# Stick-breaking attention: the next-but-one unit's scores issued ahead of half a mixing row on TensorE

## The chip, the cores and the metric

The kernel runs on one core of one Trainium2 chip. The metric is device time in microseconds (us): 1007.18 us is the median of three runs before the change (1006.9 to 1008.14). The profile and the trace are of one further execution. Engines are named as in the profile: PE is TensorE (PEld its weight loads), ACT is ScalarE, DVE is VectorE, POOL is GpSimd, SP is the engine that starts most DMAs.

## The reference

One encoder layer on x of 1024 tokens by 1024 columns, all in float32. A first sub-layer normalises x, projects it and splits the columns among three groups: A, stick-breaking attention (4 heads of 64); B, a gated recurrent block (width 512); C, sliding-window attention with sinks (4 query heads). Each group's output is normalised with its own gain, the three are laid side by side and go through one output projection, whose result is normalised and added to x. A second sub-layer is a multilayer perceptron with squared ReLU. The part that matters here is group A:

```python
z = einsum('bhqd,bhkd->bhqk', q_block, k) * scale
log_beta = log_sigmoid(z)
log_1m = where(before, log_sigmoid(-z), 0.0)
tail = cumsum(log_1m, reverse=True) - log_1m
w = where(before, exp(log_beta + tail), 0.0)
out = einsum('bhqk,bhkd->bhqd', w, v)
```

For each query t the weight of key s < t is sigmoid(z_ts) times the product of sigmoid(-z_tj) over the keys j between s and t.

## The kernel before, in words

Each engine has one program, written out by hand in one order; semaphores hold an instruction back until what it needs has been counted. Each engine works its own queue off in order. Nothing plans the order at run time, so the order of the calls in the source is the order on the engine.

Group A is worked in 16 units (`UNITS`, L420). A unit is one pair of heads and one block of 128 queries; it has two heads, numbered 2u and 2u+1 for unit u, and 128 to 1024 keys, because the attention is causal. `UNITS` runs the blocks in the order 7, 6, 5, 4, 0, 1, 2, 3 for the first pair and 4, 5, 6, 7, 3, 2, 1, 0 for the second. The steps of a head go over four engines:

- PE computes the scores of both heads of a unit into the four banks 0 to 3 (`scores`, L990).
- ACT reads the scores of a head twice: sigmoid of the negative (`left_weights`, L1391, into `sb_r`) and sigmoid (`own_weights`, L1398, into `sb_w`).
- POOL zeroes what is not before the query in the last 128 keys (L741). DVE runs the product scan from the right over `sb_r` (L2019) and multiplies it into `sb_w` (L2025).
- PE transposes the weights in blocks of 128 (`head_turn`, L941) into two banks by turns, ACT copies them out (`turned_copies`, L1414), and PE multiplies them with the values (`weighted`, L1015).

The units overlap: while unit u is being turned, the scores of unit u+2 are made. They go into the banks that unit u+1 has used, so `scores(u + 2)` waits until ACT has read both heads of unit u+1 (the semaphores `left_ready` and `beta_ready`). For unit 8 (`SPREAD_UNIT`) it also waits for a variance that DVE reads out of two of these banks (L1786, L1790).

As filling, PE works in 12 of the 16 units (`FILL_UNITS`: 0 to 3 and 6 to 13) on one row of the output projection of group B: 128 tokens by 512 columns, four contraction steps of three matmuls each (`recurrent_out`, through `token_major` and `three_passes`, L770, L772, L774). The row is cut into two halves of six matmuls. ACT evicts the row from its bank, bank 7, at the start of the next unit (`recurrent_row`, L1362).

In unit u the order on ACT is: the row of unit u-1, both sigmoids of head 2u+3, the copies of head 2u; then the first sigmoid of head 2u+4, the copies of head 2u+1, the second sigmoid of head 2u+4. Some units carry a further piece of work on ACT, such as a rounding of output weights (L1189) or a square (L1468). In unit 0 PE also has a last product of the window attention (`window_out`, L971).

After the units PE goes on with the other rows of the output projection, and then with the perceptron, which has most of the span.

Of the kernel before, what the change touches and what calls it, by code (L numbers as in the profile page):

```python
# [92 lines left out]
def encoder_layer(nc, x, w_in, lru_wa, lru_wx, swa_sinks, w_out, g_post_mix, w_ff_in,  # L93
# [4 lines left out]
    with ExitStack() as ctx:  # L98
# [327 lines left out]
        def keys(n):  # L426
            return P * (UNITS[n // 2][1] + 1)
# [3 lines left out]
        def pieces(n):  # L431
            return -(-keys(n) // BANK)
# [4 lines left out]
        def piece(n, c=0):  # L437
            return 8 + sum(pieces(m) for m in range(n)) + c
# [11 lines left out]
        FILL_UNITS = (0, 1, 2, 3, 6, 7, 8, 9, 10, 11, 12, 13)  # L450
# [8 lines left out]
        def row_of(u):  # L459
            return WINDOW_ROWS + FILL_UNITS.index(u)  # L460

        def bank_out(n):

            return 7 if n < N_EARLY else 4 + (n - N_EARLY + 3) % 4
# [302 lines left out]
        def _(pe):  # L767
# [70 lines left out]
            def token_major(slot, a_hi, a_lo, s, ks, bank, first=0, last=OUT_K - 1):  # L838

                whi, wlo = w_slot(w_hi, slot, "out"), w_slot(w_lo, slot, "out")  # L840
                for k in ks:
                    toks = slice(P * s, P * (s + 1))
                    mm = three_passes(ps[:, bank, :],
                                      (a_hi[:, k, toks], a_lo[:, k, toks]),
                                      (whi[:, k, :], wlo[:, k, :]), k == first, k == last)
                return mm
# [25 lines left out]
            def square_turns(grp, squares):  # L872

                pe.wait_ge(sq_summed, grp + 1)
                for i in range(TOK):
                    mm = nc.tensor.transpose(ps[:, SQUARE_BANKS[grp][i // 4], P * (i % 4):P * (i % 4 + 1)],
                                             squares[:, P * i:P * (i + 1)], ident[:, :])
                mm.then_inc(grp_sum, 1)
# [59 lines left out]
            def turn(i, c, n_blocks):  # L938

                for b in range(n_blocks):  # L940
                    mm = nc.tensor.transpose(ps[:, piece_bank(i), P * b:P * (b + 1)],  # L941
                                             c[:, P * b:P * (b + 1)], ident[:, :])
                mm.then_inc(turned_ready, 1)
# [13 lines left out]
            def window_out(part, half):  # L957
                n = 2 * part + half
                pe.wait_ge(turned_copied, win_piece(2 * part + 1, half) + 1)
                if n == 0:  # L960
                    pe.wait_ge(cv_shifted, 3)
                    pe.wait_ge(turned_copied, 4)
                else:
                    pe.wait_ge(win_copied, n)
                for j in range(4):
                    i, e = divmod(4 * n + j, 2)
                    v = cvtok if e else cvshift
                    at_chunk = slice(P * (4 * half + j), P * (4 * half + j + 1))
                    for kv in range(2):
                        rows = slice(HEAD * kv, HEAD * (kv + 1))  # L970
                        mm = nc.tensor.matmul(ps[rows, 6, P * j:P * (j + 1)], v[:, i, rows],  # L971
                                              turned_slot(2 * part + kv)[:, at_chunk],
                                              start=True, stop=True)
                mm.then_inc(win_out, 1)

            def scores(u):

                p, t = UNITS[u]
                if u == 0:
                    pe.wait_ge(proj_copied, 4 * N_IN)  # L980
                else:
                    pe.wait_ge(left_ready, 2 * u)
                    pe.wait_ge(beta_ready, 2 * u)
                    if u == SPREAD_UNIT:
                        pe.wait_ge(grp_var, 2)
                for c in range(pieces(2 * u)):
                    cols = slice(BANK * c, min(BANK * (c + 1), keys(2 * u)))
                    for a in range(2):
                        rows = slice(HEAD * a, HEAD * (a + 1))
                        mm = nc.tensor.matmul(ps[:, 2 * a + c, 0:cols.stop - cols.start],  # L990
                                              sq_t[p][rows, P * t:P * (t + 1)],
                                              sk_t[p][rows, cols], start=True, stop=True)
                mm.then_inc(z_ready, 1)

            def head_turn(n):
                pe.wait_ge(w_ready, n + 1)
                for c in range(pieces(n)):
                    i = piece(n, c)
                    pe.wait_ge(turned_copied, i - 1)
                    stop = min(BANK * (c + 1), keys(n))  # L1000
                    turn(i, sb_w[:, n % 4, BANK * c:stop], (stop - BANK * c) // P)

            def weighted(u):

                p, t = UNITS[u]
                if u == 0:
                    pe.wait_ge(proj_copied, 4 * N_IN)
                pe.wait_ge(turned_copied, piece(2 * u + 2))
                if u == 0:
                    pe.wait_ge(win_copied, 4)  # L1010
                elif u % CHAIN == 0:
                    pe.wait_ge(o_copied, u // CHAIN)
                for j in range(t + 1):
                    for a in range(2):
                        mm = nc.tensor.matmul(  # L1015
                            ps[HEAD * a:HEAD * (a + 1), 6, P * (t % 4):P * (t % 4 + 1)],
                            vtok[:, j, P * p + HEAD * a:P * p + HEAD * (a + 1)],
                            turned_slot(2 * u + a + 4)[:, P * j:P * (j + 1)],
                            start=j == 0, stop=j == t, skip_group_check=True)
                mm.then_inc(pv_done, 1)  # L1020

            def recurrent_out(n, ks=range(OUT_K)):

                g, s = divmod(n, TOK)
                if s == 0 and ks[0] == 0:
                    pe.wait_ge(w_lo_ready, 2 * (N_IN + g + 1))
                if ks[0]:
                    pass
                elif n == 0:
                    pe.wait_ge(mix_lo, 4)  # L1030
                    pe.wait_ge(turned_copied, 4)
                elif n < N_EARLY:
                    pe.wait_ge(row_copied, n)
                elif n == N_EARLY:
                    pe.wait_ge(row_copied, N_EARLY)
                else:
                    pe.wait_ge(turned_copied, piece(HEADS))
                mm = token_major((N_IN + g) % 2, f_hi, f_lo, s, ks, bank_out(n))
                if ks[-1] == OUT_K - 1:
                    mm.then_inc(y_ready, 1)  # L1040
# [13 lines left out]
            for u in range(len(UNITS)):  # L1054
                head_turn(2 * u)
                if u:
                    weighted(u - 1)
                if u in FILL_UNITS:
                    recurrent_out(row_of(u), range(2))
                if u == 0:  # L1060
                    window_out(1, 1)
                if u + 2 < len(UNITS):
                    scores(u + 2)
                head_turn(2 * u + 1)
                if u in FILL_UNITS:
                    recurrent_out(row_of(u), range(2, OUT_K))
                if u == SUM_UNIT:
                    square_turns(1, win_sq[:, 0, :])
# [1364 lines left out]
```

## Time and profile before

| | |
|---|---|
| median of three runs | 1007.18 us |
| the profiled execution | 1007.89 us |
| its span, from the first to the last instruction | 1006.2 us |
| PE busy | 994.9 us, 99% of the span |
| DVE busy | 779.9 us, 78% |
| ACT busy | 574.8 us, 57% |
| POOL busy | 88.7 us, 9% |

The span is shorter than the execution's time by what lies ahead of the first and behind the last instruction. Busy time counts the instructions of an engine as they overlap in time, and the ends of matmuls are modelled, so an engine that is shown busy is not always at its peak. In the timeline the durations of neighbours on one engine can overlap; the time between two starts is what one instruction holds the next one up by.

### The profile page before, as it was taken

How to read it: one execution, taken by the hardware profiler on the slowest of the kernel's cores; microseconds unless marked ns; L12 is line 12 of the kernel's file. 1: busy time of each engine (PE TensorE's matmuls, PEld its weight loads, DVE VectorE, ACT ScalarE, POOL GpSimd, SP SyncE). 2: the span in 40 equal slices, each digit the busy share in tenths (PEclk: the TensorE clock that was granted, in tenths of full speed). 3: DMA queues.
4: the chain of work that ended last, by engine and by line, in shares of the span. 5: the costliest groups of instructions: out<-in, count | busy, mean ns of one | idle time of the engine just before them, and what ended most of it. 6: DMA issues, size and time to landing. Idle time of an engine off the chain costs nothing.

```text
span 1006.2 us, 12246 instructions
## 1 busy us (share of the span) xinstructions
PE 994.9 (99%) x4874; PEld 809.1 (80%) x4874; DVE 779.9 (78%) x727; ACT 574.8 (57%) x749; POOL 88.7 (9%) x93
## 2 busy tenths in 40 slices
PE   9999999999999999999999999999999999999997
PEld 7878777887767788888888888888888888888885
DVE  6338759897795789878767778888777887777998
ACT  7434542787876457768545656433656333647346
POOL 4023203001221230000000000000000000000000
PEclk9999999999999999999999999999999999999999
DMA  9421111200101743040040031031031031035004
GB/s 337 143 87 43 42 42 43 84 2 1 43 1 43 272 168 105 1 144 24 1 134 33 1 128 41 1 126 42 1 126 42 1 126 42 1 126 209 1 1 167
DMA packets 38532, 74.81 MB, mean 74 GB/s; under 512 B 3404, under 2 KB 12108, under 8 KB 38476
## 3 DMA queue, kind: packets, MB, share of 16 engines
q1 hardware_dynamic: 38332, 74.00, 21.4%
q8 instruction: 39, 0.64, 0.3%
q14 instruction: 17, 0.14, 0.0%
q10 hardware_dynamic: 144, 0.03, 0.0%
HBM read 65.44 MB, written 8.58 MB: 74 GB/s over the span
## 4 chain that ended last, share of the span: by engine, by line
PE 90%; DVE 5%; ACT 2%; issue 1%; DMA 1%; POOL 0%; SPq 0%; DVEq 0%; ACTq 0%
PE ps L770 27%; PE ps L774 27%; PE ps L772 27%; PE ps L941 2%; PE ps L784 2%; PE ps L990 2%; PE ps L1015 2%; PE ps L867 1%; DMA xt<-in_x_turned 1%; PE ps L1088 1%; DVE m_row L1963 0%; DVE out_gained L2255 0%; DVE work L1961 0%; PE ps L971 0%; DVE y L2340 0%
## 5 line engine op out<-in xcount | busy, mean ns | idle before, releaser
L770 PE MATMUL ps<-a_op,b_op 128*128 128x512 f32 x448 | 175.4, 391 | 0.7 <-DVE a_op L2129 0.7
L774 PE MATMUL ps<-a_op,b_op 128*128 128x512 f32 x448 | 174.4, 389 | 0.0
L772 PE MATMUL ps<-a_op,b_op 128*128 128x512 f32 x448 | 174.3, 389 | 0.0
L770 PE MATMUL ps<-b_op,a_op 128*128 128x512 f32 x448 | 174.3, 389 | 0.0
L772 PE MATMUL ps<-b_op,a_op 128*128 128x512 f32 x448 | 174.3, 389 | 0.0
L774 PE MATMUL ps<-b_op,a_op 128*128 128x512 f32 x448 | 174.3, 389 | 0.0
L1565 ACT CAST a_op<-f 128x1024 fp32r<-128x1024 f32 x56 | 58.7, 1048 | 112.2 <-PE ps L774 82.5
L2140 DVE TENSOR_TENSOR b_op<-wq,b_op 128x1024 fp32r<-128x1024 f32 x96 | 117.0, 1219 | 0.0
L2129 DVE TENSOR_TENSOR a_op<-f,a_op 128x1024 fp32r<-128x1024 f32 x56 | 68.5, 1223 | 50.0 <-ACT a_op L1565 50.0
L1573 ACT CAST b_op<-wq 128x1024 fp32r<-128x1024 f32 x96 | 100.7, 1049 | 0.0
L770 PEld LDWEIGHTS ps<-a_op,b_op 128*128 128x128 f32 x448 | 84.1, 188 | 18.3 <-DVE a_op L2129 1.1
L774 PEld LDWEIGHTS ps<-a_op,b_op 128*128 128x128 f32 x448 | 84.1, 188 | 17.6
L774 PEld LDWEIGHTS ps<-b_op,a_op 128*128 128x128 f32 x448 | 84.1, 188 | 17.5
L772 PEld LDWEIGHTS ps<-b_op,a_op 128*128 128x128 f32 x448 | 84.1, 188 | 17.5
L770 PEld LDWEIGHTS ps<-b_op,a_op 128*128 128x128 f32 x448 | 84.1, 188 | 17.4
L772 PEld LDWEIGHTS ps<-a_op,b_op 128*128 128x128 f32 x448 | 84.1, 188 | 16.9
L770 PE MATMUL ps<-act_hi,w_hi 128*128 128x512 f32 x224 | 87.7, 392 | 0.0
L772 PE MATMUL ps<-act_lo,w_hi 128*128 128x512 f32 x224 | 87.2, 389 | 0.0
L774 PE MATMUL ps<-act_hi,w_lo 128*128 128x512 f32 x224 | 87.1, 389 | 0.0
L1565 ACT CAST a_op<-ut 128x1024 fp32r<-128x1024 f32 x32 | 33.7, 1052 | 83.9 <-PE ps L774 83.9
L2129 DVE TENSOR_TENSOR a_op<-ut,a_op 128x1024 fp32r<-128x1024 f32 x32 | 39.2, 1224 | 30.5 <-ACT a_op L1565 30.5
L2199 DVE TENSOR_TENSOR y<-y,ps 128x1024 f32<-128x1024 f32 x46 | 54.1, 1214 | 0.1
(228 smaller groups left out, 1739.4 us busy)
## 6 DMA issues: line engine op xcount, KB each, us to landing
wq<-in_w_ff_in SPq DMA_DIRECT2D x16, 1024.0 KB, 5.4
wq<-in_w_ff_out SPq DMA_DIRECT2D x16, 1024.0 KB, 5.1
stage<-in_w_in SPq DMA_DIRECT2D x16, 512.0 KB, 4.6
y<-in_x SPq DMA_DIRECT2D x4, 1024.0 KB, 13.2
h_spill<-y SPq DMA_DIRECT2D x8, 512.0 KB, 2.9
h_back<-h_spill SPq DMA_DIRECT2D x2, 2048.0 KB, 11.9
out<-y SPq DMA_DIRECT2D x8, 512.0 KB, 2.7
stage<-in_w_out SPq DMA_DIRECT2D x6, 512.0 KB, 3.4
```

The lines of the kernel that those rows point to most:

```text
L770: nc.tensor.matmul(dst, stat[0], mov[0], start=first, stop=False, skip_group_check=chained)
L772: nc.tensor.matmul(dst, stat[0], mov[1], start=False, stop=False, skip_group_check=chained)
L774: return nc.tensor.matmul(dst, stat[1], mov[0], start=False, stop=last, skip_group_check=chained)
L784: mm = nc.tensor.matmul(ps[:, proj_bank(0, n, half), :], w[:, k, P * n:P * (n + 1)], act[:, k, toks], start=first, stop=last, skip_group_c ...
L941: mm = nc.tensor.transpose(ps[:, piece_bank(i), P * b:P * (b + 1)], c[:, P * b:P * (b + 1)], ident[:, :])
L990: mm = nc.tensor.matmul(ps[:, 2 * a + c, 0:cols.stop - cols.start], sq_t[p][rows, P * t:P * (t + 1)], sk_t[p][rows, cols], start=True, sto ...
L1015: mm = nc.tensor.matmul(ps[HEAD * a:HEAD * (a + 1), 6, P * (t % 4):P * (t % 4 + 1)], vtok[:, j, P * p + HEAD * a:P * p + HEAD * (a + 1)], ...
L1565: nc.scalar.copy(a_slot(half)[:, 0], src).then_inc(a_hi_ready, 1)
L1573: nc.scalar.copy(b_slot(half)[:, 0], src).then_inc(b_hi_ready, 1)
L2129: nc.vector.tensor_tensor(slot[:, 1], a_source(*divmod(n, PRODUCTS), kk), slot[:, 0].bitcast(F32), ALU.subtract)\
L2140: nc.vector.tensor_tensor(slot[:, 1], src, slot[:, 0].bitcast(F32), ALU.subtract).then_inc(b_lo_ready, 1)
L2199: nc.vector.tensor_tensor(dst, dst, ps[:, bank:bank + 2, :], ALU.add)\
```

## The change

In every unit the call of `scores(u + 2)` is moved ahead of the first half of the mixing row. In unit 0 the window product keeps its place ahead of the scores, and so comes ahead of the half row too. The second half of the row stays behind the transposes of the unit's second head. No instruction, wait or buffer is changed.

```diff
                 head_turn(2 * u)
                 if u:
                     weighted(u - 1)
-                if u in FILL_UNITS:
-                    recurrent_out(row_of(u), range(2))
                 if u == 0:
                     window_out(1, 1)
                 if u + 2 < len(UNITS):
                     scores(u + 2)
+                if u in FILL_UNITS:
+                    recurrent_out(row_of(u), range(2))
                 head_turn(2 * u + 1)
                 if u in FILL_UNITS:
                     recurrent_out(row_of(u), range(2, OUT_K))
```

## Rows read from the trace of the kernel before

**Rows 1.** The page: busy time of the engines; the chain that ended last, by engine.

```profile
PE 994.9 (99%) x4874; PEld 809.1 (80%) x4874; DVE 779.9 (78%) x727; ACT 574.8 (57%) x749; POOL 88.7 (9%) x93
...
PE 90%; DVE 5%; ACT 2%; issue 1%; DMA 1%; POOL 0%; SPq 0%; DVEq 0%; ACTq 0%
```

**Rows 2.** Busy time by stretch: start:end length, engines in order, granted clock, DMA.

```profile
236.50:327.10 90.60, 89.80 (x683) 65.00 (x681) 67.33 (x68) 68.53 (x132) 20.96 (x30) 1.00 0.09 24
327.10:1000.00 672.90, 670.91 (x2986) 552.89 (x2985) 545.43 (x472) 373.93 (x412) 19.27 (x8) 1.00 0.21 74
```

**Rows 3.** Who waited for whom, 236 to 327 us: total, times, longest.

```profile
ACT sb_r L1391 <- PE ps L990: 17.0, 14, 2.6
...
PEld ps L941 <- DVE sb_w L2025: 0.3, 1, 0.3
PE ps L990 <- ACT sb_w L1398: 0.3, 1, 0.3
```

**Rows 4.** Timeline of PE in unit 9: start, duration, what.

```profile
289.27 0.39 PE L774 MATMUL ps<-w_hi,f_lo 128*128 128x512 f32 x1
289.50 0.82 PE L941 MATMUL ps<-ident,sb_w 128*128 128x128 f32 x6
...
291.50 0.50 PE L770 MATMUL ps<-w_hi,f_hi 128*128 128x512 f32 x1
...
292.76 0.40 PE L774 MATMUL ps<-w_hi,f_lo 128*128 128x512 f32 x1
293.09 1.99 PE L990 MATMUL ps<-y 64*128 64x512 f32 x8
295.01 0.87 PE L941 MATMUL ps<-ident,sb_w 128*128 128x128 f32 x6
```

**Rows 5.** Timeline of ACT from the end of unit 8 into unit 9.

```profile
287.64 0.92 ACT L1391 ACTIVATE sb_r<-ps 128x896 f32<-128x896 f32 x1 [1.64 <-PE ps L990]
288.45 0.75 ACT L1414 COPY work<-ps 128x512 f32<-128x512 f32 x2
289.07 0.95 ACT L1398 ACTIVATE sb_w<-ps 128x896 f32<-128x896 f32 x1
289.88 0.71 ACT L1362 ACTIVATE y_early<-ps,rstd 128x512 f32<-128x512 f32 x1
290.45 0.95 ACT L1391 ACTIVATE sb_r<-ps 128x896 f32<-128x896 f32 x1
291.25 0.96 ACT L1398 ACTIVATE sb_w<-ps 128x896 f32<-128x896 f32 x1
```

**Rows 6.** Timeline of unit 5: a sigmoid and the scores that waited for it.

```profile
268.30 0.52 ACT L1398 ACTIVATE sb_w<-ps 128x384 f32<-128x384 f32 x1
...
268.96 1.13 PE L990 MATMUL ps<-y 64*128 64x512 f32 x4 [0.27 <-ACT sb_w L1398]
```

**Rows 7.** Timeline of unit 10: the last sigmoid, the start of the half row.

```profile
299.18 1.07 ACT L1398 ACTIVATE sb_w<-ps 128x1024 f32<-128x1024 f32 x1
...
299.43 0.50 PE L770 MATMUL ps<-w_hi,f_hi 128*128 128x512 f32 x1
```

**Rows 8.** Timeline of unit 6: the start of the half row, the variance.

```profile
271.63 0.50 PE L770 MATMUL ps<-w_hi,f_hi 128*128 128x512 f32 x1
...
272.84 0.17 DVE L1790 TENSOR_SCALAR var<-var 128x8 f32<-128x8 f32 x1
```

**Rows 9.** Timeline of unit 0: half row, last sigmoid, window product, scores.

```profile
237.38 0.48 PE L770 MATMUL ps<-w_hi,f_hi 128*128 128x512 f32 x1
...
237.94 0.93 ACT L1398 ACTIVATE sb_w<-ps 128x896 f32<-128x896 f32 x1
...
238.96 0.32 PE L971 MATMUL ps<-rs_row,cvshift 128*64 128x128 f32 x1
...
239.98 1.56 PE L990 MATMUL ps<-y 64*128 64x512 f32 x8
```

**Rows 10.** Timeline of unit 13: the last sigmoid, the start of the half row.

```profile
319.25 0.39 ACT L1398 ACTIVATE sb_w<-ps 128x256 f32<-128x256 f32 x1
...
319.64 0.50 PE L770 MATMUL ps<-w_hi,f_hi 128*128 128x512 f32 x1
```

## The prediction

> **What bounds the kernel now.** First the busy shares and the chain of waits: PE is busy for 99% of the span and carries 90% of the chain that ended last [rows 1]. Then the stretch that the change touches, the sixteen units of the stick-breaking attention, 236.5 to 327.1 us: PE is busy 89.80 of 90.60 us, ACT 68.53, DVE 67.33, at a granted clock of 1.00, the level of 2.4 GHz. In the 672.90 us that follow up to 1000, PE is busy for 670.91 [rows 2]. So nothing later has room to take up a delay: a wait that PE gets in a unit moves all behind it. Third, who waits in the stretch: ACT waits 17.0 us in 14 places for the scores (L990); PE waits for ACT at the scores 0.3 us, in one place [rows 3]. ACT has slack, PE has none.
>
> The reader is to see in unit 9 how both engines go round. PE: transposes of the first head at 289.50 (L941), the values' products (L1015), half a mixing row from 291.50 (L770 to L774), the scores two units on at 293.09 (L990), transposes of the second head at 295.01, the other half row, next unit [rows 4]. ACT: it begins a unit with the eviction of the row that PE has just ended (L1362, 289.88), then takes the two sigmoids of the next unit's second head (L1391, L1398, the last from 291.25 to 292.21), then the copies of the transposes [rows 5]. The scores are allowed only when that last sigmoid has read its banks.
>
> **The change, part by part.** No instruction is added or removed, and no DMA is moved: the scores' four to eight matmul records per unit go ahead of the six matmuls of a half row, in 12 units (0 to 3 and 6 to 13; the other four have no row to pass, and the last two no scores). The only queue in which anything is passed is PE's; SP's, POOL's and DVE's orders stay.
>
> *The wait that it uncovers.* Before, the half row lay between the values' products and the scores, 1.59 us in unit 9 (291.50 to 293.09) [rows 4], and the last sigmoid ended under it. Now PE comes to the scores at 291.50 and the sigmoid ends at 292.21. From the end of that sigmoid to the scores where they already wait takes 0.14 us: 268.30 + 0.52 = 268.82, scores at 268.96 [rows 6]. So in unit 9 they start at 292.35 and PE stands for 0.85 us. Behind them in PE's queue stand the half row, the second head's transposes and all the rest, and ACT's copies and next row eviction wait for those, so the loss is not made up.
>
> The same subtraction, (end of the last sigmoid + 0.14) less the start of the half row, is made in each of the 12 units; the first, the largest of these and the last stand in the rows. Unit 0 has a window product in place of the values' products: PE could begin the scores at 237.38 + 0.11 (the switch, as ahead of L1015) + 1.02 (238.96 to 239.98) = 238.51, the sigmoid ends at 238.87: 0.50 [rows 9]. Unit 2 0.54, unit 7 0.89, unit 8 0.77, unit 9 0.85, unit 10 0.96 (sigmoid to 300.25, half row at 299.43) [rows 7], unit 11 0.94, unit 13 0.14 [rows 10]. Units 1, 3 and 12 have 0.30, 0.41 and 0.64 us to spare and lose nothing. Unit 6 is another case: its scores also wait for a variance that DVE ends at 273.01 (L1790), later than the sigmoid; with the same 0.14 that is 1.52 after 271.63 [rows 8]. Sum: 0.50 + 0.54 + 1.52 + 0.89 + 0.77 + 0.85 + 0.96 + 0.94 + 0.14 = 7.11 us.
>
> *What ACT gives back.* Before, the copies of a second head's transposes stood behind a sigmoid that waited for the late scores (287.64, copies only from 288.45) [rows 5]. With early scores that sigmoid is done and the copies start when the first four transposes are there, some 0.3 us earlier. This helps only where ACT's row eviction was late: in unit 9 PE's row ended at 289.66 (289.27 + 0.39) [rows 4] and its eviction began at 289.88 instead of 289.70, so 0.18. The same reading gives 0.38 in unit 10; in units 2 and 11 a square and a weight rounding also stand in ACT's way (evictions 0.74 and 1.55 us late), and only the earlier start of the copies comes back, 0.12 each. In units 7, 8 and 13 ACT came to the eviction no later than PE's row, and there is nothing to give. Sum 0.80 us; bounds: nothing, and 2.85 if all lateness went. I take 0.80, since the copies' own start is set by PE's transposes.
>
> *The switches on PE.* Between kinds of matmul PE loses a little. Transposes after scores: 295.01 - 293.09 = 1.92 us for eight records of 0.213 (512 columns at the full clock), 0.21 lost. Scores after a row: 0.33 instead of 0.23, 0.10 lost [rows 4]. A row after the values' products: also 0.10; transposes after a row: nothing (289.27 to 289.50) [rows 4]. Before, a unit pays 0.10 + 0.10 + 0.21. After, it pays scores after products 0.10 (in the waiting units part of the wait), a row after scores, and nothing for transposes after the row. A row directly after scores is not in the trace: its bounds are 0 (the best switch shown) and 0.31 (the worst shown and the slow first matmul of a row after another kind). I take 0.21, the nearest row, since what follows scores always paid it. That saves 0.10 a unit, 1.2 us in twelve; bounds 0 and 3.7.
>
> The sum: 7.11 - 0.80 - 1.2 = +5.1 us. Against the profiled execution, 1007.89 us (span 1006.2 and 1.7 around it), this makes 1013.0; that execution is 0.7 above the median of the runs shown, 1007.18, from which the forecast is 1012.3 us.
>
> What comes earlier, the sigmoid of the next unit's first head and DVE's scan behind it, has hardly anyone waiting: PE's waits for DVE's products in the whole stretch are 0.3 us, in one place [rows 3].
>
> **The rivals.** *The sigmoids move up with the scores.* Then the scores would find their banks free, the 7.11 us would be gone and the saved switches alone would stay: 1006.0 us, faster, though by less than 0.2%, the least that a measurement of this kernel can tell from no change. For it: ACT waits 17.0 us for scores, so it has the time [rows 3]. Against it: the row's eviction stands ahead of the two sigmoids in ACT's queue and begins within 0.2 us or so of the end of PE's row in most units [rows 4, 5]; the pair that matters reads scores that lay ready a unit earlier. It decides from 0.85 us of earlier start in unit 9.
>
> *Switches are worth far more than I take.* If all three old ones and the slow first matmul behind them (0.51 a unit) went, 6.1 us would be saved: +0.2 us, 1007.4. To come within 0.2% they must save 0.36 a unit. Against it: two switches between kinds stay in the new order.
>
> *PE's clock falls.* Nine waits of 0.1 to 1.5 us now break what was dense work. If the clock fell to 1.2 GHz in one unit, its 5.7 us (90.6 over 16) would cost as much again: 1018 us, and with all the eight units from 6 to 13 some 1058. Against it: PE stood still ahead of the scores of unit 5 [rows 6], and the granted clock of the whole stretch is 1.00 [rows 2]. The Trainium skill (TensorE: Matmul & The Clock Gate, section "A second HAM failure mode: psum-queue depth-cycling") says that frequent small idles between groups of matmuls can make the clock swing between half and full rate. By that rule this rival would be the outcome; in the trace of before the waits of units 4 to 6 left the clock at 1.00, so it does not bear the rule out, though its waits are shorter.
>
> **How the numbers follow.** Forecast 0.89; sigmoids moving up 0.02; switches 0.05; clock 0.04. The low end takes a free row-after-scores switch, 2.5 us better: +2.6, 1009.8. The high end takes no give-back and no saved switch: +7.1, 1014.3. I give 1009.8 to 1014.3. Faster by over 0.2%: 0.02, from the tails of the first two rivals; within 0.2%: 0.05, the rest of them; slower: 0.93, forecast and clock.
>
> **What would show it.** Right: waits of PE L990 for ACT's L1398 in units 0, 2, 7 to 11, nothing in 1, 3 and 12, and one of some 1.5 us in unit 6 that ends with DVE's L1790; PE's idle time in the stretch up from 0.8 to some 6 us and the stretch some 5 us longer, all behind it as long as before; ACT's wait for L990 far smaller and its wait for L941 larger; second head's transposes right behind the row without a gap. Wrong: scores at the place of the old half row without a wait, a stretch as long as before, or a granted clock below 1.00 in it.

## The result, and the profile after

The changed kernel takes 1013.66 us (median of five runs, 1012.3 to 1013.82), the kernel before beside it 1006.9 (1006.67 to 1008.14): a ratio of 1.0061 [1.005, 1.0071], slower by 0.6%, 6.8 us between the medians. The forecast was 1012.3. The profiled execution is the one of 1013.66, with a span of 1011.9 us.

The page of the kernel after: busy time of the engines, and the chain that ended last, by engine [rows 1].

```profile
PE 995.5 (98%) x4874; PEld 812.1 (80%) x4874; DVE 779.8 (77%) x727; ACT 575.9 (57%) x749; POOL 85.4 (8%) x93
...
PE 88%; DVE 5%; ACT 4%; issue 2%; POOL 0%; DVEq 0%; ACTq 0%
```

The same matmuls fill nearly the same time, and ACT's share of the chain has gone from 2% to 4%: PE now waits for ACT in places where it did not. The stretches of the kernel after show where (start:end length, then PE, PEld, DVE, ACT, POOL with counts, granted clock, DMA), to be held against [rows 2]; the last is a part of the first, in unit 6:

```profile
236.50:332.80 96.30, 89.53 (x675) 66.73 (x675) 66.82 (x67) 68.27 (x131) 17.68 (x30) 0.98 0.08 23
332.80:1005.70 672.90, 670.93 (x2985) 553.00 (x2985) 545.48 (x472) 374.39 (x412) 19.28 (x8) 1.00 0.21 74
272.70:276.30 3.60, 3.52 (x12) 2.38 (x13) 3.53 (x5) 1.51 (x2) 0.00 (x0) 0.59 0.00 0
```

In the 672.90 us behind the units PE is busy for 670.93 us against 670.91. From the row's matmul that follows the last unit's products (L770, 327.42 before and 333.06 after) to the end of the span it is 678.78 us before and 678.84 after. So the time that is lost is lost in the units. PE's idle time there has gone from 0.80 to 6.77 us (96.30 less 89.53), and the granted clock is 0.98: in 3.6 us of unit 6 it was 0.59, so for most of that time at the lower of its two levels, 1.2 GHz. From the first transposes (L941) the stretch took 90.89 us before (236.53 to 327.42) and takes 97.45 after (235.61 to 333.06): +6.56. The two spans differ by only 5.7 us, since the units began 0.92 us earlier in the profiled execution of the kernel after (235.61 against 236.53), behind a part that is the same in both.

Who waited for whom in the kernel after, 236 to 333 us (total, times, longest), against [rows 3]:

```profile
ACT work L1414 <- PE ps L941: 10.5, 8, 1.8
...
ACT rs_row L1414 <- PE ps L941: 7.6, 6, 2.2
ACT sb_r L1391 <- PE ps L990: 7.2, 10, 1.4
PE ps L990 <- ACT sb_w L1398: 4.7, 8, 0.9
...
PE ps L990 <- DVE var L1790: 1.5, 1, 1.5
```

ACT's wait for the scores has fallen from 17.0 to 7.2 us and its wait for the transposes has risen to 18.1 (10.5 + 7.6; before it was 2.1): ACT's slack has moved to another place, and is no smaller in sum. PE's wait at the scores has risen from 0.3 us in one place to 6.2 in nine.

Unit 9 on PE in the kernel after (start, duration, what, idle time before it), against [rows 4]:

```profile
296.10 1.99 PE L990 MATMUL ps<-y 64*128 64x512 f32 x8 [0.61 <-ACT sb_w L1398]
298.02 0.50 PE L770 MATMUL ps<-w_hi,f_hi 128*128 128x512 f32 x1
...
299.28 0.39 PE L774 MATMUL ps<-w_hi,f_lo 128*128 128x512 f32 x1
299.51 0.82 PE L941 MATMUL ps<-ident,sb_w 128*128 128x128 f32 x6
300.09 0.47 PE L770 MATMUL ps<-w_hi,f_hi 128*128 128x512 f32 x1
```

and on ACT, from unit 8 into unit 9, against [rows 5]:

```profile
290.11 0.92 ACT L1391 ACTIVATE sb_r<-ps 128x896 f32<-128x896 f32 x1 [0.82 <-PE ps L990]
292.19 0.75 ACT L1414 COPY work<-ps 128x512 f32<-128x512 f32 x2 [1.16 <-PE ps L941]
292.83 0.94 ACT L1398 ACTIVATE sb_w<-ps 128x896 f32<-128x896 f32 x1
293.64 0.70 ACT L1362 ACTIVATE y_early<-ps,rstd 128x512 f32<-128x512 f32 x1
294.22 0.93 ACT L1391 ACTIVATE sb_r<-ps 128x896 f32<-128x896 f32 x1
295.02 0.94 ACT L1398 ACTIVATE sb_w<-ps 128x896 f32<-128x896 f32 x1
```

ACT still begins the unit with the row's eviction (293.64), and the last of the two sigmoids ends at 295.02 + 0.94 = 295.96. PE's scores start 0.14 us later, at 296.10, after 0.61 us of standing still. The 0.82 and 1.16 us that ACT waits in unit 8 lie ahead of the eviction, and can't be used: the eviction needs the row, and the row is now behind the scores.

The 0.61 us are counted from the modelled end of the matmul before, which lies 0.27 us behind its start. Where nothing holds the scores, as in unit 1, PE starts them 0.20 us behind the start of the last product (L1015), and the forecast went by that. Held against it, the delay of the scores is 0.07 us more than the idle time that is shown, and unit 13 has one too, though no idle time is shown there: 325.44 - 325.10 - 0.20 = 0.14. PE in units 1 and 13 of the kernel after:

```profile
245.88 0.27 PE L1015 MATMUL ps<-rs_row,vtok 128*64 128x128 f32 x1
246.08 1.35 PE L990 MATMUL ps<-y 64*128 64x512 f32 x8
...
325.10 0.27 PE L1015 MATMUL ps<-rs_row,vtok 128*64 128x128 f32 x1
325.44 0.49 PE L990 MATMUL ps<-y 64*128 64x128 f32 x4
```

A table of the units, from the starts of the first head's transposes (L941) in both traces: the length of each unit before and after, PE's idle time at the scores as the profile shows it, the delay of the scores (their start less that of the last product, or in unit 0 of the last window product, less 0.20), and what the delay leaves of the difference.

| unit | before | after | difference | idle time at L990 | delay of the scores | left | forecast of the delay, less ACT's give-back |
|---|---|---|---|---|---|---|---|
| 0 | 7.27 | 7.72 | +0.45 | 0.36 | 0.43 | +0.02 | 0.50 |
| 1 | 7.82 | 7.68 | -0.14 | none | none | -0.14 | none |
| 2 | 6.54 | 6.93 | +0.39 | 0.47 | 0.54 | -0.15 | 0.42 |
| 3 | 6.32 | 6.16 | -0.16 | none | none | -0.16 | none |
| 6 | 6.26 | 9.18 | +2.92 | 1.45 | 1.52 | +1.40 | 1.52 |
| 7 | 6.29 | 7.04 | +0.75 | 0.81 | 0.89 | -0.14 | 0.89 |
| 8 | 6.93 | 7.57 | +0.64 | 0.70 | 0.77 | -0.13 | 0.77 |
| 9 | 7.61 | 8.11 | +0.50 | 0.61 | 0.68 | -0.18 | 0.67 |
| 10 | 7.16 | 7.70 | +0.54 | 0.61 | 0.68 | -0.14 | 0.58 |
| 11 | 7.40 | 8.21 | +0.81 | 0.88 | 0.95 | -0.14 | 0.82 |
| 12 | 6.53 | 6.40 | -0.13 | none | none | -0.13 | none |
| 13 | 5.23 | 5.22 | -0.01 | none | 0.14 | -0.15 | 0.14 |
| sum | 81.36 | 87.92 | +6.56 | 5.89 | 6.60 | -0.04 | 6.31 |

The -0.04 that is left is two things. Unit 6 stands out with +1.40; the other eleven sum to -1.44, some 0.15 saved in each of them but unit 0. PE in unit 1 and in unit 6, which have equally many keys in these scores, and the DVE instruction that released the second, in the kernel after:

```profile
246.08 1.35 PE L990 MATMUL ps<-y 64*128 64x512 f32 x8
247.36 0.50 PE L770 MATMUL ps<-w_hi,f_hi 128*128 128x512 f32 x1
...
248.86 0.93 PE L941 MATMUL ps<-ident,sb_w 128*128 128x128 f32 x7
...
272.46 0.17 DVE L1790 TENSOR_SCALAR var<-var 128x8 f32<-128x8 f32 x1
...
272.78 1.96 PE L990 MATMUL ps<-y 64*128 64x512 f32 x8 [1.45 <-DVE var L1790]
274.66 0.79 PE L770 MATMUL ps<-w_hi,f_hi 128*128 128x512 f32 x1
275.25 0.63 PE L772 MATMUL ps<-w_lo,f_hi 128*128 128x512 f32 x1
...
277.12 0.49 PE L941 MATMUL ps<-ident,sb_w 128*128 128x128 f32 x3
```

In unit 1 the scores hold PE for 1.28 us (246.08 to 247.36) and the half row for 1.50; in unit 6 for 1.88 and 2.46. That is 0.60 + 0.96 = 1.56 us lost to the lower clock, after 1.45 us of idle time. Without it unit 6 would have -0.16 left, like the others, and the whole stretch would be +5.0.

The Trainium skill (TensorE: Matmul & The Clock Gate, section "A second HAM failure mode: psum-queue depth-cycling") says that small idles between groups of matmuls can make the clock swing between half and full rate. This trace agrees in one unit only, and there behind one long wait: 0.59 over 3.6 us. Behind the eight other waits, of 0.27 to 0.88 us, the granted clock stayed at 1.00.

### The profile page after: what moved, and what is told of

Its sections match the earlier page's. It is cut to its first block, busy times and chain, and to the rows that moved or that the text cites. A ratio compares the mean times of both kernels' runs of the same rounds, so it can differ in the third digit from the quotient of the medians.

```text
span 1011.9 us, 12246 instructions
## 1 busy us (share of the span) xinstructions
PE 995.5 (98%) x4874; PEld 812.1 (80%) x4874; DVE 779.8 (77%) x727; ACT 575.9 (57%) x749; POOL 85.4 (8%) x93
## 4 chain that ended last, share of the span: by engine, by line
PE 88%; DVE 5%; ACT 4%; issue 2%; POOL 0%; DVEq 0%; ACTq 0%
PE ps L770 27%; PE ps L774 27%; PE ps L772 27%; PE ps L784 2%; PE ps L990 2%; PE ps L941 1%; PE ps L1015 1%; PE ps L867 1%; ACT sb_w L1398 1%; PE ps L1088 1%; DVE m_row L1963 0%; DVE out_gained L2255 0%; PE ps L851 0%; DVE work L1961 0%; DVE y L2340 0%
## 5 line engine op out<-in xcount | busy, mean ns | idle before, releaser
L770 PE MATMUL ps<-a_op,b_op 128*128 128x512 f32 x448 | 175.4, 392 | 0.7 <-DVE a_op L2129 0.7
L770 PE MATMUL ps<-b_op,a_op 128*128 128x512 f32 x448 | 174.3, 389 | 0.0
L770 PEld LDWEIGHTS ps<-a_op,b_op 128*128 128x128 f32 x448 | 84.1, 188 | 18.2 <-DVE a_op L2129 1.1
L770 PEld LDWEIGHTS ps<-b_op,a_op 128*128 128x128 f32 x448 | 84.1, 188 | 17.4
L770 PE MATMUL ps<-act_hi,w_hi 128*128 128x512 f32 x224 | 87.7, 392 | 0.0
```

The source lines that it names most:

```text
L770: nc.tensor.matmul(dst, stat[0], mov[0], start=first, stop=False, skip_group_check=chained)
```

## The experiments

Three theories stand against each other. *The wait* (W in the expectations): the time goes where PE stands for ACT's last sigmoid, and in unit 6 for DVE's variance; a unit without such a wait loses nothing. *The switch* (S): the new order of kinds of matmul costs by itself, 6.76 over 12, some 0.56 us in every reordered unit, and the waits only take the place of others. *The clock* (C): the lower clock comes with the many waits as such, and would come without unit 6's too.

**Only the units without a wait.** The scores go ahead in units 1, 3 and 12 alone.

```diff
-                if u in FILL_UNITS:
+                if u in FILL_UNITS and u not in (1, 3, 12):
                     recurrent_out(row_of(u), range(2))
 ...
                     scores(u + 2)
+                if u in (1, 3, 12):
+                    recurrent_out(row_of(u), range(2))
```

> The scores go ahead of the half row in units 1, 3 and 12 alone, the three in which the trace of the changed kernel shows no wait of PE at the scores. Theory W (the loss is PE's wait for ACT's last sigmoid and, in unit 6, for DVE's variance): no wait appears, 0.1 us a unit is saved on switches between kinds of matmul, so 1006.9 - 0.3 = 1006.6 us, not to be told from before. Theory S (the new sequence of kinds of matmul itself costs time on PE; 6.8 us over 12 units is 0.56 a unit): 1006.9 + 1.7 = 1008.6 us.

Measured: 1006.63 us against 1006.98, a ratio of 0.9997 [0.9988, 1.0006]. PE's waits at the scores are 0.3 us in one place, as before. The three units lose nothing, where the switch theory wanted 1.7 us. The gain of 0.35 us is near what the table's three rows would give (0.43), but is too small to be told from none.

**All units but 6.**

```diff
-                if u in FILL_UNITS:
+                if u in FILL_UNITS and u not in (0, 1, 2, 3, 7, 8, 9, 10, 11, 12, 13):
                     recurrent_out(row_of(u), range(2))
 ...
                     scores(u + 2)
+                if u in (0, 1, 2, 3, 7, 8, 9, 10, 11, 12, 13):
+                    recurrent_out(row_of(u), range(2))
```

> The scores go ahead in all units of the change but unit 6, which keeps its old order. Theory W with the clock as a consequence of unit 6 alone: of the changed kernel's loss the wait of 1.45 us goes and with it the 1.6 us that the matmuls behind it lost at the lower granted clock; the other waits stay at 4.6 us, 1.1 us are saved on switches: 1006.9 + 3.5 = 1010.4 us, granted clock 1.00 in the whole stretch. Theory C (the clock falls sooner or later behind waits of 0.5 to 0.9 us as well): a stretch of granted clock near 0.6 shows up behind another unit, and the time stays at 1011.9 us or above.

Measured: 1010.83 us, 1.0038 [1.0025, 1.005]. A stretch of this kernel, and its waits for ACT's sigmoid from 236 to 333 us (here L1400):

```profile
236.00:325.00 89.00, 83.92 (x643) 62.93 (x642) 65.81 (x64) 65.43 (x123) 18.57 (x28) 1.00 0.09 25
```

```profile
PE ps L990 <- ACT sb_w L1400: 4.7, 8, 0.9
```

The eight waits are those of the kernel after, the one of unit 5 that was there before among them, 4.7 us in sum, and the clock is 1.00 throughout. In none of the five executions is the mean clock below 0.998. So these waits did not bring the clock down by themselves, and unit 6 alone is worth the other 2.8 us between the medians.

**The variance earlier.** The kernel after, with DVE's variance one head earlier (behind head 12 instead of head 13), so that it ends sooner.

```diff
-                if n == 2 * SUM_UNIT + 5:
+                if n == 2 * SUM_UNIT + 4:
                     turned_variance(1)
```

> The changed kernel, and DVE makes its variance one head earlier, behind head 12 instead of head 13. The scores of unit 6 then wait for ACT's last sigmoid only: the wait falls from 1.45 to some 0.9 us. Theory W, the clock fell because of that long wait: 0.5 us of wait and 1.6 us of lower clock go, 1013.7 - 2.1 = 1011.6 us, granted clock 1.00 behind unit 6. Theory C (the clock falls behind the waits of units 4 to 6 taken together, whatever ends the last one): 0.5 us goes alone, 1013.1 us, and the granted clock behind unit 6 is again near 0.6.

Measured: 1011.63 us, 1.0044 [1.003, 1.0058], 2.0 us below the kernel after. Unit 6 on PE, and the stretch behind its wait:

```profile
272.65 1.35 PE L990 MATMUL ps<-y 64*128 64x512 f32 x8 [0.87 <-ACT sb_w L1398]
```

```profile
272.60:276.30 3.70, 3.65 (x20) 2.72 (x21) 3.63 (x5) 2.33 (x4) 0.60 (x1) 1.00 0.00 0
```

The wait is 0.87 instead of 1.45 us and ends with the sigmoid: with the variance out of the way the wait of unit 6 is like the others'. The matmuls behind it go at 1.00, and the five executions lie between 1011.17 and 1011.89 us, with no longer ones among them. The clock theory wanted 1013.1.

**The sigmoids ahead of the row's eviction.** The kernel after, with ACT's two sigmoids of head 2u+3 before the eviction of the row of unit u-1.

```diff
-                if a == 0 and u - 1 in FILL_UNITS:
-                    recurrent_row(row_of(u - 1))
 ...
                     if n + LEAD < HEADS:
                         weights(n + LEAD)
+                    if a == 0 and u - 1 in FILL_UNITS:
+                        recurrent_row(row_of(u - 1))
                     turned_copies(n)
```

> The changed kernel, and on ACT the two sigmoids of head 2u+3 go ahead of the eviction of the row of unit u-1. Theory W: the waits for ACT fall by the 0.57 us of the eviction and by what the eviction itself waited for PE: units 2, 7, 8 and 13 to nothing, units 9 and 10 to under 0.1, unit 11 (a weight rounding stands ahead) to 0.3; unit 0 (0.36) and unit 6 (1.45 and 1.6 of lower clock) stay. Sum 3.8, less 1.2 on switches: 1006.9 + 2.6 = 1009.5 us. Theory S: what ACT does first changes nothing, the time stays at 1013.7 us.

Measured: 1008.31 us (eleven runs, 1007.58 to 1010.1), 1.0015 [1.0006, 1.0023]. With the order of the matmuls as in the kernel after, 5.4 us of its loss are gone, and 4.0 to 4.3 if it is held against 1012.3 and 1012.6, the executions of the kernel after at full clock. The expectation of 1009.5 had counted in 1.6 us of lower clock, which most executions did not have. The waits at the scores, 236 to 333 us:

```profile
PE ps L990 <- DVE var L1790: 1.5, 1, 1.5
...
PE ps L990 <- ACT sb_w L1398: 0.9, 3, 0.4
```

Only unit 6's wait has stayed, which has nothing to do with the sigmoids, and three short ones, in units 0, 5 and 11. So it is ACT's queue, the eviction of a row ahead of the sigmoid that frees the banks, that made the waits. But unit 6 of this kernel looks otherwise than in the kernel after:

```profile
272.60 1.35 PE L990 MATMUL ps<-y 64*128 64x512 f32 x8 [1.48 <-DVE var L1790]
273.88 0.50 PE L770 MATMUL ps<-w_hi,f_hi 128*128 128x512 f32 x1
```

```profile
272.60:276.30 3.70, 3.70 (x20) 2.76 (x21) 3.63 (x5) 1.75 (x3) 0.00 (x0) 1.00 0.00 0
```

The same wait, even 0.03 us longer, and here the clock stayed at 1.00: the scores hold PE for 1.28 us. Most of this kernel's eleven executions lie at 1007.58 to 1008.62 us, two at 1009.77 and 1010.1 with a mean granted clock lower by 0.001 to 0.003. In the kernel after, the executions with a mean clock of 0.996 took 1013.66 to 1013.82, those with 0.998 and 0.999 took 1012.3 and 1012.6. So, by the times and mean clocks, the lower clock behind this wait comes in some executions and not in others; the place of the fall is seen in the one profiled execution alone.

**The sigmoids first, and only in chosen units.** The edit above, with the scores ahead in units 1, 2, 3, 7 to 10, 12 and 13 alone, those without a wait in that run.

```diff
-                if u in FILL_UNITS:
+                if u in FILL_UNITS and u not in (1, 2, 3, 7, 8, 9, 10, 12, 13):
                     recurrent_out(row_of(u), range(2))
 ...
                     scores(u + 2)
+                if u in (1, 2, 3, 7, 8, 9, 10, 12, 13):
+                    recurrent_out(row_of(u), range(2))
```

> A candidate for a better version: on ACT the sigmoids ahead of the row's eviction, and on PE the scores ahead of the half row only in units 1, 2, 3, 7, 8, 9, 10, 12 and 13, where nothing is then left to wait for but 0.1 us in all. Theory W: nine units save 0.1 us each on switches between kinds of matmul and give back 0.1: 1007.0 - 0.8 = 1006.2 us, at the limit of what can be told from before. Theory S: 1007.0 + 9 times 0.56 = 1012.0 us.

Measured: 1006.67 us against 1007.09, 0.9996 [0.9987, 1.0005]: no difference that can be told, and 0.5 us above what the wait theory said. The expectation had missed two new waits, one in unit 11, where the old order stands behind the later eviction, and one at the end of the units, where a product (L1015, at 324.08) stands 0.41 us for ACT's copies, as one does in the fourth experiment. The one in unit 11:

```profile
305.76 0.50 PE L770 MATMUL ps<-w_hi,f_hi 128*128 128x512 f32 x1 [0.79 <-ACT y_early L1364]
```

The next row needs the bank that ACT now empties later. A wait moved off the scores came back at the row.

**More work for ACT, in both orders.** The first half of each row is evicted twice, some 0.45 us more on ACT ahead of the sigmoids in 12 units; once in the kernel before, once in the kernel after.

```diff
+                if n >= WINDOW_ROWS:
+                    after(nc.scalar.activation(dst[:, 0:256], ps[:, bank_out(n), 0:256], ACT.Copy,
+                                               scale=rstd[:, s:s + 1]))
```

> The kernel before, and ACT evicts the first half of each row of the units twice, some 0.45 us more work ahead of the two sigmoids in twelve units. Theory W: in the old order the half row on PE covers the sigmoids with 0.6 us or more to spare in units 1 to 3 and 7 to 13; only unit 4, which has no half row (0.45), and the copies ahead of unit 14's products (0.3) are late: 1007.0 + 0.7 = 1007.7 us. A rival by which ACT's work shows in either order: twelve times 0.45, 1012.4 us.

> The changed kernel with the same double eviction. Theory W: each unit that waits for the sigmoids waits 0.45 us longer: units 2, 7 to 11 and 13 in full (3.1), units 1 and 3 by what exceeds their slack (0.25), and 0.7 as in the old order: 4.1 us on top of the changed kernel, 1012.4 to 1013.7 without and with a fall of the clock behind unit 6, so 1016.5 to 1017.8 us. Theory S (the waits are beside the point): 0.7 on top, 1013.1 to 1014.4 us.

Measured: in the kernel before 1008.1 us, 1.001 [1.0001, 1.0019], about +1; in the kernel after 1016.2 (1015.8 to 1017.2), 1.0094 [1.0079, 1.0108]. The second is to be held against the kernel after at full clock, 1012.3 to 1012.6, since its own clock did not fall: about +3.8. In the order of before the half row hides most of ACT's extra work; in the new order most of it falls on PE. The waits at the scores of the second, 236 to 333 us, and two of its units, 2 and 11:

```profile
PE ps L990 <- ACT sb_w L1401: 8.9, 10, 1.4
...
PE ps L990 <- DVE var L1793: 1.0, 1, 1.0
```

```profile
254.39 0.49 PE L990 MATMUL ps<-y 64*128 64x128 f32 x4 [0.97 <-ACT sb_w L1401]
...
314.36 0.92 PE L990 MATMUL ps<-y 64*128 64x384 f32 x4 [1.39 <-ACT sb_w L1401]
```

They have grown by 0.50 and 0.51 us, about what was put ahead of the sigmoid. Unit 6 has gone the other way, from 1.45 to 1.00 us, because PE comes to it later and DVE does not. In this kernel there are waits of up to 1.4 us and the clock did not fall.

## Why the prediction was right or wrong

- **PE bounds, nothing behind takes up a delay: shown.** What follows the units takes 678.78 us before and 678.84 after.
- **The waits at the scores: right in place, slightly too short in sum.** The delays are 6.60 us in nine units, 6.31 forecast (7.11 less 0.80). Units 1, 3 and 12 are free as said, unit 6 waits for the variance, 1.52 against 1.52, and units 7, 8 and 13 are as forecast; unit 0 is 0.07 lower. Removing what stands ahead of the sigmoid removes the waits and adding to it lengthens them, in the fourth and the last experiment, so the cause is shown, not only the place.
- **What ACT gives back: too large, 0.45 us where 0.80 was taken.** In unit 9 the eviction begins at 293.64, right behind the row (its last matmul starts at 293.20), so the 0.18 us of lateness in [rows 5] are gone: the delay is 0.68 instead of 0.85. In unit 10 0.28 of the 0.38 came back. In units 2 and 11 nothing did, where 0.12 each was taken: the eviction begins as long behind the unit's first transposes as before, 0.94 against 0.95 us and 1.77 against 1.75.
- **The switches: right in kind, more than taken.** Scores to row in unit 9 is 298.02 - 296.10 = 1.92 us, the 0.21 loss that was taken from the nearest row, and transposes follow a row in 0.23 with no loss. What is left of the table without the clock is -1.60 us (-0.04 - 1.56), against -1.2. That figure is a difference, but one part of it that the forecast lacked can be read: the second head's transposes hold PE for 0.58 us behind the row (299.51 to 300.09) and held it for 0.63 behind the scores (295.01 in [rows 4] to the row below). That is 0.05 us a unit on top of the 0.10.

```profile
295.64 0.47 PE L770 MATMUL ps<-w_hi,f_hi 128*128 128x512 f32 x1
```

- **The sum at full clock: +5.0 us in the stretch, +5.1 forecast.** The 0.29 us more of waits and the 0.40 more that the switches save cancel, and that is luck.
- **The step that missed is the clock.** It was made a rival with a chance of 0.04, as something that takes the place of the forecast at a price of a whole unit or more, and a granted clock below 1.00 was named as a sign that the prediction is wrong. The sign came: the clock fell in one unit, on top of the waits, by the times in three of five executions, and cost 1.56 us there. The argument against it went from waits of 0.3 us to one of 1.5 us, and the price went by the unit when the trace shows 3.6 us. That is why the median is 1013.66 and not 1012.3 to 1012.6. The forecast needed a term of 1.6 us with a chance of perhaps one half. That 1013.66 still lies below the high end of 1014.3 is luck, since that end was made of other terms, the give-back and the switches. The second and third experiment bear out where the term comes from: without the long wait, or with 0.87 us of it, the clock is 1.00 and the times are 1010.83 and 1011.63.
- **The other rivals fell.** The sigmoids don't move up by themselves (ACT's 0.82 and 1.16 us of slack lie ahead of an eviction that stays), and the switches save some 0.15 us a unit, far from the 0.51 of that rival.

What stays open: why the same wait in unit 6, 1.45 to 1.48 us, is followed by the lower clock, by their times, in three of five executions of one kernel and in two of eleven of the other. In the 6.60 us up to the end of that wait PE was busy for 4.62 us in the profiled execution where the clock fell (266.18 to 272.78) and for 4.59 in the one of the fourth experiment, where it did not (266.00 to 272.60), so how much PE had stood still in them does not tell the two apart.

## What to carry to other kernels

Work without a waiting partner, put between two dependent steps of the engine that bounds the kernel, is worth the wait that it covers, and that wait is read as the release (here the end of a sigmoid and 0.14 us) less the moment at which the engine would be there without it. Before a step is moved up, every semaphore that it waits for is followed to the engine that sets it, and the question is what stands ahead of that in its queue; here it was the eviction of the very row that served as cover, and in one unit a variance on a third engine. A single long wait may cost more than its length, as the one of 1.45 us did here when the clock fell behind it, so it is worth taking out the longest first.

## What the runs showed of the hardware that was not expected

A wait of 1.45 us on PE was followed by a granted clock of 0.59 over 3.6 us, with matmuls of 0.63 us in place of 0.39, and the full clock came back behind it. By the times it comes in some executions only, as told above. It was seen behind no other wait that was profiled here, of up to 1.39 us in the last experiment and 1.48 in the fourth.
